# A token-major first norm at the entry of a two-layer decoder step: sums over the free axis before the transposes

## The chip, the cores and the metric

The program runs on one core of a Trainium2 chip. Its engines work side by side and meet through semaphores: PE (TensorE) multiplies and transposes, ACT (ScalarE) and DVE (VectorE) work elementwise, POOL (GpSimd) and SP (SyncE) mostly issue transfers here. The metric is the device time of one execution in microseconds, lower is better.

## What is computed

The reference is one inference step of a decoder trunk for 256 prompt tokens and 8 sample tokens that share all weights. Ahead of the layers stands a layer norm over the 1024 channels of each token, and its result feeds both token mixers of layer 1:

```python
def layer_norm(x, g, b):
    xf = x.astype(jnp.float32)
    mu = jnp.mean(xf, -1, keepdims=True)
    var = jnp.mean(jnp.square(xf - mu), -1, keepdims=True)
    return ((xf - mu) * lax.rsqrt(var + EPS)).astype(x.dtype) * g + b

hp = layer_norm(x_prompt, ln_in_g, ln_in_b)
hs = layer_norm(x_sample, ln_in_g, ln_in_b)
for l in range(DEPTH):
    hp, kv, win, st = trunk_layer(hp, pos_p, None, None, None, p)
    hs, kv, win, st = trunk_layer(hs, pos_s, past, cache_win_kv[:, l], state_gla[:, l], p)
```

A layer holds one wide input projection (queries, keys and values, gates), sparse attention and gated linear attention, two up-projections, an output projection, a norm, a squared-ReLU network of width 4096 and a second norm.

## The kernel before

All activations lie with channels on partitions: hT holds 8 blocks of 128 channels by 264 tokens (256 and 8). Weights come in tiles of 256 columns, 61 a layer, through a ring of four slots wt that SP fills in order; a slot is loaded again when PE has used its tile. Every matmul operand is split in two parts. ACT rounds a tile to whi (split_hi, L1169), DVE subtracts to wlo (split_lo, L1518), and likewise x_hi (L1175) and x_lo (L1524) for activations. PE then makes three products per block of channels: whi with x_hi, whi with x_lo, wlo with x_hi. Results gather in the two banks of acc; the counts acc_ready and acc_done pass a bank between PE and the engine that empties it. The other pairs of banks are tr, sc and o (in the code tb, sc and ob).

Nothing plans the order: each engine has one program in its own order, written out by hand, and waits on counts of the others.

The entry runs once, before the loop over layers. The inputs land in xin, tokens on partitions in three groups (TG: 128, 128 and 8 tokens), in 1024 columns. PE transposes 128-column pieces (L617) and DVE copies them to hT (L1498). Then the mean of each token, which is a sum across partitions and blocks: DVE adds eight blocks to one (add_chunks, L1511: 1056, 528 and 264 columns), PE multiplies with a matrix of ones (L633), ACT scales the sum (L1179), DVE subtracts it (L1531). ACT squares (L1181, L1183), DVE adds again (L1511), PE multiplies with ones again (L635), and ACT makes the inverse root from logarithm and exponential (L1187, L1189). Last, per block: DVE multiplies by scale and inverse root (L1539), ACT adds the offset (L1192) and makes x_hi, DVE makes x_lo. Scale and offset stand in lv, which PE and DVE make out of vecr (L1501).

Between these steps ACT splits weight tiles 0 and 1 (T_Q and T_Q + 1), and DVE subtracts them. The first product on PE is q0 and q1 together, block by block as x_lo comes (split_pair, L691 to L693), from weight tile 0; then q2 and q3 from tile 1 (split_chunk, L677 to L679). ACT's next step is the split of tile 2, into the buffer that tile 0 had, so it waits until q1 is complete:

```python
elif T_Q + 2 <= t < SPLIT_A or t > SPLIT_B + 1:
    act.wait_ge(*tile_used(l, t - 2))
act.wait_ge(*landed(l, t))
```

Behind that split ACT empties q0 and q1, and only then can PE begin q2. POOL loads the layer's small parameters (L529 to L545) once lv is made, since it loads vecr anew.

Of the kernel before, what the change touches and what calls it, by code (L numbers as in the profile page):

```python
# [20 lines left out]
D = 1024  # L21
# [80 lines left out]
def build(nc, A, O):  # L102
# [43 lines left out]
    with ExitStack() as ctx:  # L146
# [154 lines left out]
        sumx, sumq = mu, rs  # L301
        xin = mgT[:, 0:12, :].rearrange("p a b -> p (a b)")[:, 0:3072].rearrange("p (g f) -> p g f", g=3)
# [22 lines left out]
        ini = {n: sem("in_" + n) for n in ("add", "tr", "trc", "sum", "mu", "cen", "sq", "var", "rs", "h", "zero")}  # L325
# [180 lines left out]
        def _(pool):  # L506
# [15 lines left out]
            pool.wait_ge(ini["trc"], 7)  # L522
# [80 lines left out]
            pool.wait_ge(ini["trc"], 13)  # L603
# [6 lines left out]
        def _(pe):  # L610
# [9 lines left out]
            for n in range(6):  # L620
                g, half = n // 2, n % 2
                if n >= 2:
                    pe.wait_ge(ini["trc"], n - 1)
                m = TG[g][1]
                for c in range(4):
                    ins = tr(tb.banks[n % 2][:, 128 * c:128 * c + m], xin[0:m, g, (4 * half + c) * 128:(4 * half + c) * 128 + 128], 0, m)
                ins.then_inc(ini["tr"], 1)
            pe.wait_ge(ini["trc"], 5)
            pe.wait_ge(lnv_in, 32)
            tr(tb.banks[0][:, 0:V_N], vecr[:, :], 0, V_N).then_inc(ini["tr"], 1)  # L630
            pe.wait_ge(ini["trc"], 7)
            pe.wait_ge(ini["add"], 3)
            mm(sc.banks[0][:, 0:NT], ones, sq[:, 0, :], start=True, stop=True).then_inc(ini["sum"], 1)  # L633
            pe.wait_ge(ini["add"], 6)
            mm(sc.banks[1][:, 0:NT], ones, sq[:, 0, :], start=True, stop=True).then_inc(ini["var"], 1)  # L635
# [504 lines left out]
            for n in range(6):  # L1140
                g, half = n // 2, n % 2
                c0, m = TG[g]
                if n >= 2:
                    pe.wait_ge(ini["trc"], 6 + n)
# [6 lines left out]
        def _(act):  # L1151
            A_ = nc.scalar.activation
            act.preload_act_table_set("natural_log_exp_and_others")
            act.sem_inc(acc.done, 2)
            act.sem_inc(sc.done, 2)
            act.sem_inc(ob.done, 2)
# [19 lines left out]

            split_hi(0, T_Q)
            act.wait_ge(ini["sum"], 1)
            A_(mu, sc.banks[0][:, 0:NT], ACT.Copy, scale=1.0 / D).then_inc(ini["mu"], 1)  # L1179
            act.wait_ge(ini["cen"], 1)  # L1180
            A_(sq[:, 0:4, :], hT[:, 0:4, :], ACT.Square).then_inc(ini["sq"], 1)  # L1181
            act.wait_ge(ini["cen"], 2)
            A_(sq[:, 4:8, :], hT[:, 4:8, :], ACT.Square).then_inc(ini["sq"], 1)  # L1183
            split_hi(0, T_Q + 1)
            act.wait_ge(tables_in, 16)
            act.wait_ge(ini["var"], 1)
            A_(rs, sc.banks[1][:, 0:NT], ACT.Ln, scale=1.0 / D, bias=epsc).then_inc(ini["rs"], 1)  # L1187
            act.wait_ge(ini["rs"], 1)
            A_(rs, rs, ACT.Exp, scale=-0.5).then_inc(ini["rs"], 1)  # L1189
            for c in range(KD):  # L1190
                act.wait_ge(ini["cen"], c + 3)
                A_(hT[:, c, :], hT[:, c, :], ACT.Identity, bias=lv[:, 8 + c:9 + c]).then_inc(h_ready.sem, 1)  # L1192
                x_part_hi(0, c)

# [295 lines left out]
        def _(dve):  # L1490
            V = nc.vector
            dve.sem_inc(tb.done, 2)
            dve.sem_inc(mixers_done.sem, 1)
            for n in range(6):
                g, half = n // 2, n % 2
                c0, m = TG[g]
                dve.wait_ge(ini["tr"], n + 1)
                V.tensor_copy(hT[:, 4 * half:4 * half + 4, c0:c0 + m],  # L1498
                              tb.banks[n % 2][:, :].rearrange("p (c t) -> p c t", c=4)[:, :, 0:m]).then_inc(ini["trc"], 1)
            dve.wait_ge(ini["tr"], 7)  # L1500
            V.tensor_copy(lv[:, :], tb.banks[0][:, 0:V_N]).then_inc(ini["trc"], 1)  # L1501

            def bc(a, n):

                return a[:, None, :].to_broadcast([128, n, NT])

# [566 lines left out]
```

## Time and profile before

| | us |
|---|---|
| runs shown (median, lowest, highest of 3) | 1055.88, 1053.91, 1056.93 |
| profiled execution, its own time | 1057.43 |
| its span, first to last instruction | 1055.7 |
| PE busy in the span | 948.2 (90%) |
| DVE busy | 672.9 (64%) |
| ACT busy | 498.6 (47%) |
| POOL busy | 136.2 (13%) |
| mean granted TensorE clock | 0.965 of full |

A busy share is the time in which an engine had an instruction under way. PE's is modelled for pipelined matmuls, so 90% is not 90% of its peak rate. What a stage is worth is read from the waits of that stage.

### The profile page before, as it was taken

To read this page: it belongs to the slowest core of one execution; us is meant where nothing else is said; L and a number is where in the kernel's file an instruction comes from. 1 tells how busy PE (TensorE), PEld (TensorE's weight loads), DVE (VectorE), ACT (ScalarE), POOL (GpSimd) and SP (SyncE) were. 2 spreads that over 40 slices of the span, in tenths; PEclk is the share of its full clock that TensorE was granted. 3 is DMA by queue.
4 is the path that set the end of the run, shared out by engine and by line. 5 is a ranking of instruction groups with operands and counts; after the bars stand their busy time and mean duration, and the time that the engine had idled before them with its cause. 6 is when DMAs were issued, how large, how long until landed. Compare 5 with 4: busy or idle time off the path is not lost.

```text
span 1055.7 us, 18713 instructions
## 1 busy us (share of the span) xinstructions
PE 948.2 (90%) x7551; PEld 873.7 (83%) x7551; DVE 672.9 (64%) x1267; ACT 498.6 (47%) x982; POOL 136.2 (13%) x204
## 2 busy tenths in 40 slices
PE   2898998989897999999979889999889799999993
PEld 1887777877797999999978777887769799999992
DVE  5457668768677776544464766866867676754434
ACT  3432335554556666443453232555456665643432
POOL 5001721000103000001230153200010300000110
PEclk9999998989998999999989999999999899999997
DMA  9485952222343565555747594322235445655521
GB/s 245 117 212 167 217 194 80 82 80 56 110 160 120 163 197 169 191 176 184 186 120 214 158 236 166 108 68 73 75 90 173 142 141 179 194 168 198 166 76 41
DMA packets 159224, 155.55 MB, mean 147 GB/s; under 512 B 21282, under 2 KB 154754, under 8 KB 159074
## 3 DMA queue, kind: packets, MB, share of 16 engines
q1 hardware_dynamic: 155634, 142.44, 46.2%
q0 software_dynamic: 3504, 11.91, 3.7%
q8 instruction: 60, 0.98, 0.4%
q14 instruction: 26, 0.21, 0.1%
HBM read 149.27 MB, written 9.24 MB: 150 GB/s over the span
## 4 chain that ended last, share of the span: by engine, by line
PE 73%; DVE 15%; ACT 4%; issue 3%; SPq 3%; DMA 2%; POOL 0%; ACTq 0%; DVEq 0%
PE acc L677 18%; PE acc L678 18%; PE acc L679 18%; PE tr L617 3%; PE sc L805 3%; PE acc L654 2%; DVE wlo L1518 1%; DVE st L1732 1%; DVE wlo L1563 1%; SPq L450 1%; DMA PS<-in_cache_win_kv 1%; PE sc L850 1%; PE acc L691 1%; DVE PT L1757 1%; PE acc L693 1%
## 5 line engine op out<-in xcount | busy, mean ns | idle before, releaser
L1518 DVE TENSOR_TENSOR wlo<-wt,whi 128x1024 fp32r<-128x1024 f32 x176 | 212.4, 1244 | 111.0 <-ACT whi L1169 109.6
L1169 ACT ACTIVATE whi<-wt 128x1024 fp32r<-128x1024 f32 x176 | 176.7, 1048 | 96.0 <-PE acc L679 72.0
L677 PE MATMUL acc<-big_parts,whi 128*128 128x264 f32 x704 | 200.7, 285 | 1.1 <-DVE wlo L1518 0.7
L678 PE MATMUL acc<-big_parts,whi 128*128 128x264 f32 x704 | 199.6, 283 | 0.0
L679 PE MATMUL acc<-big_parts,wlo 128*128 128x264 f32 x704 | 199.4, 283 | 0.0
L679 PE MATMUL acc<-x_parts,wlo 128*128 128x264 f32 x576 | 167.9, 292 | 0.0
L677 PE MATMUL acc<-h_parts,whi 128*128 128x264 f32 x480 | 136.4, 284 | 1.0 <-DVE wlo L1518 1.0
L678 PE MATMUL acc<-h_parts,whi 128*128 128x264 f32 x480 | 136.0, 283 | 0.0
L679 PE MATMUL acc<-h_parts,wlo 128*128 128x264 f32 x480 | 135.9, 283 | 0.0
L677 PEld LDWEIGHTS acc<-big_parts,whi 128*128 128x128 f32 x704 | 132.6, 188 | 2.3 <-DVE wlo L1518 1.5
L678 PEld LDWEIGHTS acc<-big_parts,whi 128*128 128x128 f32 x704 | 132.6, 188 | 0.1
L679 PEld LDWEIGHTS acc<-big_parts,wlo 128*128 128x128 f32 x704 | 132.0, 188 | 0.0
L679 PEld LDWEIGHTS acc<-x_parts,wlo 128*128 128x128 f32 x576 | 113.2, 197 | 0.0
L677 PE MATMUL acc<-x_parts,h_parts 128*128 128x264 f32 x352 | 108.0, 307 | 4.8 <-DVE wlo L1563 4.8
L678 PE MATMUL acc<-x_parts,h_parts 128*128 128x264 f32 x352 | 103.2, 293 | 0.0
L1206 ACT ACTIVATE onT<-acc 128x264 f32<-128x264 f32 x96 | 37.4, 390 | 126.9 <-PE acc L679 116.0
L677 PEld LDWEIGHTS acc<-h_parts,whi 128*128 128x128 f32 x480 | 90.4, 188 | 1.4 <-DVE wlo L1518 1.4
L678 PEld LDWEIGHTS acc<-h_parts,whi 128*128 128x128 f32 x480 | 90.5, 188 | 0.0
L679 PEld LDWEIGHTS acc<-h_parts,wlo 128*128 128x128 f32 x480 | 90.0, 187 | 0.0
L1206 ACT ACTIVATE BIG<-acc 128x264 f32<-128x264 f32 x68 | 26.2, 388 | 109.2 <-PE acc L679 99.9
L677 PEld LDWEIGHTS acc<-x_parts,h_parts 128*128 128x128 f32 x352 | 69.9, 199 | 7.3 <-DVE wlo L1563 5.7
L1563 DVE TENSOR_TENSOR wlo<-wt,h_parts 128x1024 fp32r<-128x1024 f32 x40 | 48.9, 1227 | 39.6 <-ACT h_parts L1215 39.5
(320 smaller groups left out, 1764.6 us busy)
## 6 DMA issues: line engine op xcount, KB each, us to landing
wt<-in_mlp_w SPq DMA_DIRECT2D x64, 1024.0 KB, 5.3
wt<-in_w_in SPq DMA_DIRECT2D x34, 1024.0 KB, 5.4
wt<-in_w_out SPq DMA_DIRECT2D x8, 1024.0 KB, 5.3
BIG<-in_cache_nsa_kv SPq DMA_DIRECT2D x24, 256.0 KB, 5.1
wt<-in_w_in SPq DMA_DIRECT2D x16, 256.0 KB, 4.5
wt<-in_w_nsa_up SPq DMA_DIRECT2D x16, 256.0 KB, 3.9
wt<-in_w_gla_up SPq DMA_DIRECT2D x8, 512.0 KB, 4.9
out_win_kv_sample<-in_cache_win_kv POOLq DMA_DIRECT2D x2, 2040.0 KB, 12.9
```

The lines of the kernel that those rows point to most:

```text
L450: sp.dma_start(stg[s % 3][64 * pg:64 * pg + 64, :, :], src).then_inc(cache_in[s % 3].sem, 16)
L617: return nc.tensor.transpose(out, in_, cst[p0:p0 + np_, C_ID + p0:C_ID + p0 + np_])
L654: ins = mm(bank[0:m, 0:NT], w(k, n), mv(k), start=(first and k == 0), stop=(last and k == kn - 1))
L677: mm(bank[:, 0:NT], w[0](k0 + k, n), hi(k0 + k), start=(first and k == 0), stop=False)
L678: mm(bank[:, 0:NT], w[0](k0 + k, n), lo(k0 + k), start=False, stop=False)
L679: ins = mm(bank[:, 0:NT], w[1](k0 + k, n), hi(k0 + k), start=False, stop=(last and k == kn - 1))
L691: mm(o, w[0](k, n), hi(k), start=(k == 0), stop=False)
L805: mm(b[:, 0:270], wk, rows, start=(lp == 0), stop=(lp == 15))
L1169: A_(whi[hi_buf(t)][:, 4 * a:4 * a + 4, :], wt[slot_of(l, t)][:, 1024 * a:1024 * a + 1024].rearrange("p (k n) -> p k n", k=4), ACT.Copy).t ...
L1206: A_(dst, acc.bank(name)[0:m, 0:NT], func, **kw).then_inc(acc.done, 1)
L1518: V.tensor_tensor(wlo[slot_of(l, t)][:, 4 * a:4 * a + 4, :], wt[slot_of(l, t)][:, 1024 * a:1024 * a + 1024].rearrange("p (k n) -> p k n", ...
L1563: V.tensor_tensor(wlo[slot_of(l, t)][:, :, cols], wt[slot_of(l, t)][:, :].rearrange("p (k n) -> p k n", k=KD)[:, :, cols], gate_hi(e), ALU ...
```

## The change

The norm is made while tokens lie on partitions, so that sums run along the columns of xin. DVE makes the sum (tensor_reduce), the mean (tensor_scalar on one column) and the centred values (tensor_scalar with the mean as a pointer to one number per partition), group by group. ACT squares with an accumulated sum, and makes the inverse root on one column. DVE multiplies by it (scaled). PE then transposes the finished rows into eight banks of 264 columns, and ACT takes each block straight out of PSUM with scale and offset as pointers and writes hT. The copies, the tree adds, the matmuls with ones and the per-block multiplication on DVE are gone. ACT splits tile 0 after the statistics and tile 1 after the fourth block; DVE subtracts tile 0 after lv and tile 1 after the sixth x_lo. The counts that said at the start that banks are free are now raised where the transposes have been read. Line numbers of the new kernel: statistics L1514 to L1525 on DVE and L1179 to L1183 on ACT, transposes L619, hT L1189, x_hi L1172, x_lo L1509, split_hi L1166, split_lo L1503.

```diff
--- before.py
+++ after.py
@@ -299,6 +299,8 @@
         upb = qT[:, 0:2, :]
         yb, mu, rs, musq = onT[:, 0:2, :], onT[:, 2, :], onT[:, 3, :], onT[:, 0, :]
         sumx, sumq = mu, rs
+        xst = sb("xst", [128, 3, 4])
+        xsq = mgT[:, 12:16, :].rearrange("p a b -> p (a b)")[:, 0:1024]
         xin = mgT[:, 0:12, :].rearrange("p a b -> p (a b)")[:, 0:3072].rearrange("p (g f) -> p g f", g=3)
 
         acc = Banks(acc_plan, sem("acc_ready"), sem("acc_done"), [pb("acc0"), pb("acc1")])
@@ -322,7 +324,7 @@
         gate_in = Steps(sem("gate_in"), 16)
         stored = sem("stored")
 
-        ini = {n: sem("in_" + n) for n in ("add", "tr", "trc", "sum", "mu", "cen", "sq", "var", "rs", "h", "zero")}
+        ini = {n: sem("in_" + n) for n in ("tr", "trc", "sum", "cen", "sq", "var", "rs", "sc", "zero")}
         dve_link = Steps(sem("dve_link"), 0)
         act_link = Steps(sem("act_link"), 0)
         DVE_LINKS, ACT_LINKS = LINKS
@@ -519,7 +521,7 @@
             pool.memset(gates[:, 2, :], 0.0).then_inc(ini["zero"], 1)
 
             pool.wait_ge(ini["zero"], 10)
-            pool.wait_ge(ini["trc"], 7)
+            pool.wait_ge(ini["trc"], 1)
             for l in range(LAYERS):
                 def row(name, pat, **kw):
                     return A[name][bass.ds(l, 1)].rearrange(pat, **kw)
@@ -600,7 +602,7 @@
 
                 chunk_sums(0, res1)
                 chunk_sums(1, res2)
-            pool.wait_ge(ini["trc"], 13)
+            pool.wait_ge(ini["trc"], 7)
             pool.dma_start(O["y_prompt"][0].rearrange("(g p) f -> p g f", p=128), xin[:, 0:2, :]).then_inc(stored, 16)
             pool.dma_start(O["y_sample"].rearrange("s t f -> (s t) f"), xin[0:NS, 2, :]).then_inc(stored, 16)
             pool.wait_ge(stored, 16 * (STORES * LAYERS + 2))
@@ -617,22 +619,20 @@
                 return nc.tensor.transpose(out, in_, cst[p0:p0 + np_, C_ID + p0:C_ID + p0 + np_])
 
 
-            for n in range(6):
-                g, half = n // 2, n % 2
-                if n >= 2:
-                    pe.wait_ge(ini["trc"], n - 1)
-                m = TG[g][1]
-                for c in range(4):
-                    ins = tr(tb.banks[n % 2][:, 128 * c:128 * c + m], xin[0:m, g, (4 * half + c) * 128:(4 * half + c) * 128 + 128], 0, m)
-                ins.then_inc(ini["tr"], 1)
-            pe.wait_ge(ini["trc"], 5)
             pe.wait_ge(lnv_in, 32)
             tr(tb.banks[0][:, 0:V_N], vecr[:, :], 0, V_N).then_inc(ini["tr"], 1)
-            pe.wait_ge(ini["trc"], 7)
-            pe.wait_ge(ini["add"], 3)
-            mm(sc.banks[0][:, 0:NT], ones, sq[:, 0, :], start=True, stop=True).then_inc(ini["sum"], 1)
-            pe.wait_ge(ini["add"], 6)
-            mm(sc.banks[1][:, 0:NT], ones, sq[:, 0, :], start=True, stop=True).then_inc(ini["var"], 1)
+            first = [acc.banks[0], acc.banks[1], ob.banks[0], ob.banks[1], sc.banks[0], sc.banks[1]]
+            for g, (c0, m) in enumerate(TG):
+                pe.wait_ge(ini["sc"], g + 1)
+                for c in range(6):
+                    ins = tr(first[c][:, c0:c0 + m], xin[0:m, g, 128 * c:128 * c + 128], 0, m)
+            ins.then_inc(ini["tr"], 1)
+            for c in range(6, 8):
+                if c == 6:
+                    pe.wait_ge(ini["trc"], 1)
+                for g, (c0, m) in enumerate(TG):
+                    ins = tr(tb.banks[c % 2][:, c0:c0 + m], xin[0:m, g, 128 * c:128 * c + 128], 0, m)
+                ins.then_inc(ini["tr"], 1)
             pe.wait_ge(tables_in, 16)
 
             for l in range(LAYERS):
@@ -1141,7 +1141,7 @@
                 g, half = n // 2, n % 2
                 c0, m = TG[g]
                 if n >= 2:
-                    pe.wait_ge(ini["trc"], 6 + n)
+                    pe.wait_ge(ini["trc"], n)
                 for c in range(4):
                     ins = tr(tb.banks[n % 2][0:m, 128 * c:128 * c + 128], hT[:, 4 * half + c, c0:c0 + m], 0, 128)
                 ins.then_inc(ini["tr"], 1)
@@ -1151,9 +1151,6 @@
         def _(act):
             A_ = nc.scalar.activation
             act.preload_act_table_set("natural_log_exp_and_others")
-            act.sem_inc(acc.done, 2)
-            act.sem_inc(sc.done, 2)
-            act.sem_inc(ob.done, 2)
 
             def split_hi(l, t, halves=(0, 1)):
 
@@ -1174,23 +1171,27 @@
                 act.wait_ge(h_ready.sem, h_ready.at(l, c + 1))
                 A_(x_hi[:, c, :], hT[:, c, :], ACT.Copy).then_inc(x_hi_d.sem, 1)
 
+            act.wait_ge(tables_in, 16)
+            for g, (c0, m) in enumerate(TG):
+                act.wait_ge(ini["cen"], g + 1)
+                if g > 0:
+                    act.wait_ge(ini["sq"], g)
+                A_(xsq[0:m, :], xin[0:m, g, :], ACT.Square, accum_out=xst[0:m, g, 2:3]).then_inc(ini["sq"], 1)
+                act.wait_ge(ini["sq"], g + 1)
+                A_(xst[0:m, g, 3:4], xst[0:m, g, 2:3], ACT.Ln, scale=1.0 / D, bias=epsc[0:m, :]).then_inc(ini["var"], 1)
+                act.wait_ge(ini["var"], g + 1)
+                A_(xst[0:m, g, 3:4], xst[0:m, g, 3:4], ACT.Exp, scale=-0.5).then_inc(ini["rs"], 1)
             split_hi(0, T_Q)
-            act.wait_ge(ini["sum"], 1)
-            A_(mu, sc.banks[0][:, 0:NT], ACT.Copy, scale=1.0 / D).then_inc(ini["mu"], 1)
-            act.wait_ge(ini["cen"], 1)
-            A_(sq[:, 0:4, :], hT[:, 0:4, :], ACT.Square).then_inc(ini["sq"], 1)
-            act.wait_ge(ini["cen"], 2)
-            A_(sq[:, 4:8, :], hT[:, 4:8, :], ACT.Square).then_inc(ini["sq"], 1)
-            split_hi(0, T_Q + 1)
-            act.wait_ge(tables_in, 16)
-            act.wait_ge(ini["var"], 1)
-            A_(rs, sc.banks[1][:, 0:NT], ACT.Ln, scale=1.0 / D, bias=epsc).then_inc(ini["rs"], 1)
-            act.wait_ge(ini["rs"], 1)
-            A_(rs, rs, ACT.Exp, scale=-0.5).then_inc(ini["rs"], 1)
+            first = [acc.banks[0], acc.banks[1], ob.banks[0], ob.banks[1], sc.banks[0], sc.banks[1], tb.banks[0], tb.banks[1]]
+            act.wait_ge(ini["trc"], 1)
             for c in range(KD):
-                act.wait_ge(ini["cen"], c + 3)
-                A_(hT[:, c, :], hT[:, c, :], ACT.Identity, bias=lv[:, 8 + c:9 + c]).then_inc(h_ready.sem, 1)
+                act.wait_ge(ini["tr"], 2 if c < 6 else c - 3)
+                A_(hT[:, c, :], first[c][:, 0:NT], ACT.Identity, scale=lv[:, c:c + 1], bias=lv[:, 8 + c:9 + c]).then_inc(h_ready.sem, 1)
                 x_part_hi(0, c)
+                if c in (1, 3, 5):
+                    act.sem_inc((acc, ob, sc)[c // 2].done, 2)
+                if c == 3:
+                    split_hi(0, T_Q + 1)
 
             for l in range(LAYERS):
                 links = [0]
@@ -1489,27 +1490,11 @@
         @block.vector
         def _(dve):
             V = nc.vector
-            dve.sem_inc(tb.done, 2)
             dve.sem_inc(mixers_done.sem, 1)
-            for n in range(6):
-                g, half = n // 2, n % 2
-                c0, m = TG[g]
-                dve.wait_ge(ini["tr"], n + 1)
-                V.tensor_copy(hT[:, 4 * half:4 * half + 4, c0:c0 + m],
-                              tb.banks[n % 2][:, :].rearrange("p (c t) -> p c t", c=4)[:, :, 0:m]).then_inc(ini["trc"], 1)
-            dve.wait_ge(ini["tr"], 7)
-            V.tensor_copy(lv[:, :], tb.banks[0][:, 0:V_N]).then_inc(ini["trc"], 1)
 
             def bc(a, n):
 
                 return a[:, None, :].to_broadcast([128, n, NT])
-
-            def add_chunks(a, n0):
-
-                for n, half in enumerate((4, 2, 1)):
-                    src = a if n == 0 else sq
-                    V.tensor_tensor(sq[:, 0:half, :], src[:, 0:half, :], src[:, half:2 * half, :], ALU.add).then_inc(ini["add"], 1)
-                    dve.wait_ge(ini["add"], n0 + n + 1)
 
             def split_lo(l, t, halves=(0, 1)):
 
@@ -1523,24 +1508,38 @@
                 dve.wait_ge(x_hi_d.sem, x_hi_d.at(l, c + 1))
                 V.tensor_tensor(x_lo[:, c, :], hT[:, c, :], x_hi[:, c, :], ALU.subtract).then_inc(x_lo_d.sem, 1)
 
-            dve.wait_ge(ini["trc"], 7)
-            add_chunks(hT, 0)
-            split_lo(0, T_Q, (0,))
-            dve.wait_ge(ini["mu"], 1)
-            for c in (0, 4):
-                V.tensor_tensor(hT[:, c:c + 4, :], hT[:, c:c + 4, :], bc(mu, 4), ALU.subtract).then_inc(ini["cen"], 1)
-            split_lo(0, T_Q, (1,))
-            dve.wait_ge(ini["sq"], 2)
-            add_chunks(sq, 3)
-            split_lo(0, T_Q + 1)
-            dve.wait_ge(ini["cen"], 2)
-            dve.wait_ge(ini["rs"], 2)
+            def centre(g):
+
+                m = TG[g][1]
+                V.tensor_reduce(xst[0:m, g, 0:1], xin[0:m, g, :], AX, ALU.add).then_inc(ini["sum"], 1)
+                dve.wait_ge(ini["sum"], 2 * g + 1)
+                V.tensor_scalar(xst[0:m, g, 1:2], xst[0:m, g, 0:1], 1.0 / D, None, ALU.mult).then_inc(ini["sum"], 1)
+                dve.wait_ge(ini["sum"], 2 * g + 2)
+                V.tensor_scalar(xin[0:m, g, :], xin[0:m, g, :], xst[0:m, g, 1:2], None, ALU.subtract).then_inc(ini["cen"], 1)
+
+            def scaled(g):
+
+                m = TG[g][1]
+                dve.wait_ge(ini["cen"], g + 1)
+                dve.wait_ge(ini["rs"], g + 1)
+                V.tensor_scalar(xin[0:m, g, :], xin[0:m, g, :], xst[0:m, g, 3:4], None, ALU.mult).then_inc(ini["sc"], 1)
+
+            dve.wait_ge(x_in, 64)
+            centre(0)
+            centre(1)
+            scaled(0)
+            centre(2)
+            scaled(1)
+            scaled(2)
+            dve.wait_ge(ini["tr"], 1)
+            V.tensor_copy(lv[:, :], tb.banks[0][:, 0:V_N]).then_inc(ini["trc"], 1)
+            split_lo(0, T_Q)
             for c in range(KD):
-                V.scalar_tensor_tensor(hT[:, c, :], hT[:, c, :], lv[:, c:c + 1], rs, ALU.mult, ALU.mult).then_inc(ini["cen"], 1)
-                if c >= 2:
-                    x_part_lo(0, c - 2)
-            x_part_lo(0, 6)
-            x_part_lo(0, 7)
+                x_part_lo(0, c)
+                if c == 5:
+                    split_lo(0, T_Q + 1)
+            dve.wait_ge(h_ready.sem, h_ready.at(0, 8))
+            dve.sem_inc(tb.done, 2)
 
             for l in range(LAYERS):
                 links = [0]
@@ -2010,7 +2009,7 @@
             for n in range(6):
                 g, half = n // 2, n % 2
                 m = TG[g][1]
-                dve.wait_ge(ini["tr"], 8 + n)
+                dve.wait_ge(ini["tr"], 5 + n)
                 V.tensor_copy(xin[0:m, g, 512 * half:512 * half + 512], tb.banks[n % 2][0:m, :]).then_inc(ini["trc"], 1)
 
 
```

How ACT's instructions stand at the entry, from its table load to the first of the blocks; each name is the buffer that is written, after the arrow those that are read, and acc, o, sc and tr are PSUM banks. Before:

```order
L1153 ACT_TABLE_LOAD
L1169 ACTIVATE whi<-wt 128x1024 [waits w_landed0]
L1169 ACTIVATE whi<-wt 128x1024
L1179 ACTIVATE onT<-sc 128x264 [waits in_sum]
L1181 ACTIVATE mgT<-hT 128x1056 [waits in_cen]
L1183 ACTIVATE mgT<-hT 128x1056 [waits in_cen]
L1169 ACTIVATE whi<-wt 128x1024 [waits w_landed1]
L1169 ACTIVATE whi<-wt 128x1024
L1187 ACTIVATE onT<-sc,cst 128x264 [waits in_var,tables_in]
L1189 ACTIVATE onT<-onT 128x264 [waits in_rs]
L1192 ACTIVATE hT<-hT,lv 128x264 [waits in_cen]
L1175 ACTIVATE x_parts<-hT 128x264 [waits h_ready]
```

With the change, the third group's statistics and what follows, to the fifth block:

```order
L1179 ACTIVATE mgT,xst<-mgT 8x1024 [waits in_sq,in_cen]
L1181 ACTIVATE xst<-xst,cst 8x1 [waits in_sq]
L1183 ACTIVATE xst<-xst 8x1 [waits in_var]
L1166 ACTIVATE whi<-wt 128x1024 [waits w_landed0]
L1166 ACTIVATE whi<-wt 128x1024
L1189 ACTIVATE hT<-acc,lv 128x264 [waits in_tr,in_trc]
L1172 ACTIVATE x_parts<-hT 128x264 [waits h_ready]
...
L1172 ACTIVATE x_parts<-hT 128x264 [waits h_ready]
L1166 ACTIVATE whi<-wt 128x1024 [waits w_landed1]
L1166 ACTIVATE whi<-wt 128x1024
L1189 ACTIVATE hT<-sc,lv 128x264 [waits in_tr]
L1172 ACTIVATE x_parts<-hT 128x264 [waits h_ready]
```

Both weight splits have moved: tile 0's from ahead of the statistics to behind them, tile 1's from ahead of the inverse root into the run of blocks.

How DVE's instructions stand with the change, from the third group's sum to the split of tile 2:

```order
L1514 TENSOR_REDUCE xst<-mgT 8x1
L1516 TENSOR_SCALAR xst<-xst 8x1 [waits in_sum]
L1518 TENSOR_SCALAR mgT<-mgT,xst 8x1024 [waits in_sum]
L1525 TENSOR_SCALAR mgT<-mgT,xst 128x1024 [waits in_rs,in_cen]
L1525 TENSOR_SCALAR mgT<-mgT,xst 8x1024 [waits in_rs,in_cen]
L1535 COPY lv<-tr 128x65 [waits in_tr]
L1503 TENSOR_TENSOR wlo<-wt,whi 128x1024 [waits w_hi] x2
L1509 TENSOR_TENSOR x_parts<-hT,x_parts 128x264 [waits x_hi_d] x6
L1503 TENSOR_TENSOR wlo<-wt,whi 128x1024 [waits w_hi] x2
L1509 TENSOR_TENSOR x_parts<-hT,x_parts 128x264 [waits x_hi_d] x2
L1503 TENSOR_TENSOR wlo<-wt,whi 128x1024 [waits h_ready,w_hi]
```

Tile 1's two subtractions now stand between the sixth and the seventh x_lo; before, all tile subtractions of tiles 0 and 1 stood ahead of the first one.

## Rows read from the trace of the kernel before

**Rows 1.** The page's first line: the span of the profiled execution.

```profile
span 1055.7 us, 18713 instructions
```

**Rows 2.** The chain of waits in order of time, 0 to 30: start, length, what.

```profile
2.56 4.86 DMA ptab<-in_page_table
...
23.27 0.44 DVE mgT L1511
...
23.74 2.36 DVE wlo L1518 x2
...
27.68 0.45 DVE x_parts L1524
...
28.26 0.56 PE acc L691
```

**Rows 3.** Instructions in order of time: start, length, engine, line, operation; idle before, releaser.

```profile
13.92 0.94 POOL L529 DMA_DIRECT2D wsm<-in_w_in  x1 [9.23 <-issue]
...
21.11 1.04 ACT L1169 ACTIVATE whi<-wt 128x1024 fp32r<-128x1024 f32 x1
...
26.67 0.51 ACT L1192 ACTIVATE hT<-hT,lv 128x264 f32<-128x264 f32 x1 [0.63 <-DVE hT L1539]
...
27.55 0.50 ACT L1192 ACTIVATE hT<-hT,lv 128x264 f32<-128x264 f32 x1
...
36.66 1.06 ACT L1169 ACTIVATE whi<-wt 128x1024 fp32r<-128x1024 f32 x1 [2.98 <-PE acc L693]
...
39.08 0.36 PE L677 MATMUL acc<-x_parts,whi 128*128 128x264 f32 x1 [2.46 <-DVE wlo L1518]
...
63.90 0.22 PE L617 MATMUL tr<-cst,vecr 65*128 65x65 f32 x1
```

**Rows 4.** DVE's instructions by form, whole span: busy us, mean ns | idle before.

```profile
L1732 DVE TENSOR_REDUCE st<-sc 128x2 f32<-128x512 f32 x16 | 11.1, 692 | 0.6
...
L1732 DVE TENSOR_REDUCE st<-sc 128x2 f32<-128x256 f32 x16 | 6.8, 425 | 0.5
...
L1743 DVE TENSOR_SCALAR PS<-PS,st 128x256 f32<-128x256 f32 x16 | 5.7, 354 | 0.6
...
L1733 DVE TENSOR_SCALAR st<-st 128x2 f32<-128x2 f32 x32 | 5.4, 169 | 1.1
...
L1742 DVE TENSOR_SCALAR PS<-PS,st 128x128 f32<-128x128 f32 x16 | 4.6, 287 | 0.6
```

**Rows 5.** ACT's instructions by form, whole span, same columns.

```profile
L1301 ACT ACTIVATION_READ_ACCUMULATOR PS<-sc,st 128x1 f32 x32 | 6.2, 193 | 0.0
...
L1183 ACT ACTIVATE mgT<-hT 128x1056 f32<-128x1056 f32 x1 | 1.1, 1083 | 0.1
...
L1266 ACT ACTIVATE hb<-sc 128x1 f32<-128x1 f32 x4 | 0.7, 171 | 17.6 <-PE sc L808 17.6
...
L1187 ACT ACTIVATE onT<-sc,cst 128x264 f32<-128x264 f32 x1 | 0.5, 480 | 2.0 <-PE sc L635 2.0
...
L1179 ACT ACTIVATE onT<-sc 128x264 f32<-128x264 f32 x1 | 0.4, 390 | 1.0 <-PE sc L633 1.0
```

**Rows 6.** Stretches: length, then busy (instructions) of PE, PEld, DVE, ACT, POOL; clock, DMA share, GB/s.

```profile
28.20:33.00 4.80, 4.74 (x21) 4.78 (x22) 4.25 (x11) 4.64 (x12) 0.00 (x0) 1.00 0.53 115
33.40:36.30 2.90, 2.90 (x26) 2.90 (x25) 0.43 (x1) 0.28 (x1) 0.00 (x0) 1.00 0.00 0
...
40.10:43.40 3.30, 3.30 (x17) 3.30 (x16) 0.01 (x1) 0.00 (x0) 0.00 (x0) 0.50 0.34 113
```

**Rows 7.** DMA issues to 40 us (KB each, us to landing), and the issue of tile 2.

```profile
Sst<-in_state_gla POOLq DMA_DIRECT2D x4, 256.0 KB, 8.0
...
cst<-in_consts SPq DMA_DIRECT2D x1, 686.5 KB, 6.3
...
15.08 1.15 SPq L433 DMA_DIRECT2D wt<-in_w_in  x1
...
wt<-in_w_in SPq DMA_DIRECT2D x1, 1024.0 KB, 8.6
```

## The prediction

> **What bounds the kernel now.** I read the page first: a span of 1055.7 us [rows 1], the profiled run's own time being 1057.43, so 1.7 us lie around the span. That run is 1.55 above the median of 1055.88; I make the sum on its timeline and take the saving off the median. Then the chain of waits from the start, then the order of time on ACT and DVE there, then the prices of single forms in the whole run, last the granted clock and the landings.
>
> The chain of waits shows that until 28.26 nothing of the first projection can begin: the inputs land at 2.56 + 4.86 = 7.42, and the chain goes through the first norm on DVE, ACT and PE before the first L691 matmul [rows 2]. These 20.8 us stand in series with everything. The next stop matters as much: ACT may split weight tile 2 only when q0 and q1 are complete, at 36.66 [rows 3]. ACT's work there, the evacuations, SP's reload of tile 0's slot and all later layers follow from it in unchanged code. So I predict the time of this one event; what it moves is what the kernel gains, unless something later takes it back.
>
> **The change part by part.** *Removed*: the transposes of raw x with six copies, two rounds of tree adds on DVE, two matmuls with the ones matrix, the broadcast subtract, and eight scalar_tensor_tensor on DVE. All lay on the chain; I do not credit them one by one, since the new chain is built up from 7.5.
>
> *DVE statistics.* tensor_reduce costs 0.692 at 512 columns and 0.425 at 256, so 1.04 ns a column and 1.23 at 1024 [rows 4]. A tensor_scalar with a pointer costs 0.354 at 256 and 0.287 at 128: 0.52 ns a column, 0.75 at 1024 [rows 4]. The tiny one is 0.17 [rows 4]. Rows of 1024 are not in the trace; the slope is taken beyond its ends. Until the centred third group there are three reduces (3.69), three tiny ones (0.51), three subtractions and scaled(0) (3.00), and ten gaps. Gaps are 0.03: an add started at 23.27, took 0.44, and the dependent next operation began at 23.74 [rows 2]. Sum 7.5 from 7.5: 15.0. The group of eight rows costs as much as a full one, since columns are what is paid.
>
> A rule speaks against such a chain. The Trainium skill, "VectorE: DVE Perf Modes", section "The DRAIN you can't avoid", says a flush of about the operation's length less 266 ns follows every DVE operation. Laid on top of the durations it would add about 0.95 to each reduce and 0.5 to each long tensor_scalar, some 5 us, and by it the saving would be gone. The 0.03 gap shows that the durations hold it here, so the sum stands without it and I give it no chance of its own.
>
> *ACT statistics.* Square of 1024 columns: 1.05 from 1.083 at 1056; the accumulator read after it 0.19; Ln and Exp of one column about 0.26 and 0.19, from 0.171 for a one-column copy [rows 5], 0.09 for the pointer bias (next paragraph) and a little for SBUF; with waits 1.9 in all. Groups 0 and 1 hide under DVE's next group; the third does not: 15.0 + 1.9 = 16.9. The tables that ACT now waits for were issued right behind the page table (2.56 [rows 2]) and took 6.3 [rows 7], so about 9.1, before the first Square at 9.75. ACT then splits tile 0, which used to lie under the norm: 2.0, until 18.95. Meanwhile DVE scales the third group (to 17.7), PE transposes it (about 1 us) and DVE copies lv; all are done when ACT is.
>
> *The chain per 128 channels.* Before, ACT started a channel block every 0.88 (26.67, 27.55) [rows 3]; DVE's two operations set almost the same pace. Now ACT alone makes hT from PSUM, with pointer scale and pointer bias. A PSUM read costs 0.390 without a pointer, 0.480 with one [rows 5]; no row has two, so between 0.48 and, twice the step, 0.57. I take 0.57, the same step again, and so a period of 0.97. The first x_lo ended 1.46 after its ACT start (26.67 to 27.68 + 0.45) [rows 2, 3], now 1.55. acc.done is raised only after block 1, at 18.95 + 2 x 0.97 = 20.9; both halves of tile 0's wlo are ready by 20.4. **PE starts at 21.0 instead of 28.26.**
>
> *What gives part of that back.* Tile 1's split now stands inside the chain: 2.0 on ACT after block 3 (22.85 to 24.85) and 2.36 on DVE after x_lo(5) [rows 2]. It has data: in the old run ACT worked on tile 1 from 21.11 [rows 3]. Blocks 4 and 5 start at 24.85 and 25.8; x_lo(5) ends at 27.4; DVE's split ends at 29.75; x_lo(6) and x_lo(7) end at 30.2 and 30.65. PE, at 0.23 a matmul in the old start and 0.11 to 0.12 later [rows 6], has done block 5 by about 28.2 and pauses for 2 us. Blocks 6 and 7 are twelve matmuls: the last starts near 31.6. q0 and q1 used to run on without such a pause; now the last block is bound by DVE. With the same 0.3 to ACT, the event comes at 31.95 instead of 36.66: **4.7 us earlier.**
>
> *Others, costed at nothing.* POOL's seventeen loads of layer 0 wait for lv and start at 17.9 instead of 13.92 [rows 3]; the first reader, PE's transposition of vecr, stood at 63.90 [rows 3] and will stand near 59. The issues took some ten us and the last landing 8.0 [rows 7], so they end near 36 and the cover is over 20 us. If that cover went, at most the 4 us of delay would show. Tile 2 was issued at 15.08 and took 8.6: about 24 [rows 7], well ahead of 31.95, and POOL's later start only clears its way. SP's queue is unchanged. The transposes land in the banks acc, ob, sc and tr; ACT raises the done counts of the first three after its reads and DVE that of tr at the end. Only acc's has a waiter near by, and it is in the sum.
>
> *The sum.* -4.7 on the profiled run, 1052.7; off the median, 1051.2. The unknowns: a free second pointer would give 6 x 0.09 = 0.5 more (5.2), over the six blocks ahead of DVE's split; PE staying at half rate over the twelve last matmuls costs 12 x 0.11 = 1.3 (3.4). The forecast's own range is thus 1050.7 to 1052.5. A measurement of this kernel tells about 0.3% from no change, 3.2 us.
>
> **The rivals.** *The clock does not come back.* The old run granted 0.50 between 40.1 and 43.4, after PE had stood until 39.08 for 2.5 us; the first 4.8 us read 1.00, yet 21 matmuls took 4.80 there and 26 took 2.90 later, so I read its start at 1.2 GHz by the spacing and the rest at 2.4 [rows 3, 6]. Now PE has two pauses in a row, 2 us before block 6 and 2.5 before q2. If the 60 matmuls of blocks 6 and 7, q2 and q3 all run at half rate, that is 60 x 0.11 = 6.6 less the 3.3 us stretch's 1.6 that was paid already: 5.0 lost, 1056.2, no change. For it speaks that there are more pauses than before. Against it: the old 0.50 stretch ended after 3.3 us of matmuls, and the new work between pauses is as dense. Chance 0.12. [...]
>
> *The same, carried on: slower.* It decides where half rate outlasts q3: the next 48 matmuls (kv0, kv1) at 0.11 cost 5.3, which gives 1061. Every matmul past some 45 beyond the old stretch turns the gain into a loss. The old run came back after 3.3 us; it would take a stay at half rate of three times that. Chance 0.05.
>
> *tensor_scalar over 1024 columns at the reduce's slope.* Four lie before the third Square; at 1.04 ns a column each costs 0.47 more, 1.9 together: 1053.1, a saving of 2.8 and so no change that can be told. The two pointer rows with their halved slope speak against. Chance 0.07.
>
> *Given back later.* If q2 to kv3 meets a transfer that does not move with the event, up to all of it goes: 1055.9. For it: POOL's loads now end some 4 us later and meet SP's tile 4. Against: every SP load is released by PE's progress, and DMA stood at 0.00 from 33.4 to 36.3 [rows 6]. Chance 0.07. That the change does not do what it says, with hT still waiting for a broadcast mean or variance, I give 0.01 (no change): the instruction order shows none left.
>
> **How the numbers follow.** The forecast has 0.68: 1051.2. No change sums to 0.12 + 0.07 + 0.07 + 0.01 = 0.27; slower 0.05. The three runs of before spread 3 us, so 1 to 1.5 us stand beyond each end: below, 1050.7 less 1.5 gives 1049.2; above, the range takes in the tensor_scalar case and most of the no-change cases, up to 1055.9. What it leaves out is the slower case and the upper part of the first rival.
>
> **What would show it.** Right: reduces of 1.23 and tensor_scalars of 0.75; the third Exp at 16.9; first L691 near 21; a pause of PE of 2 us inside q0 and q1, ended by x_parts after DVE's split of tile 1; ACT's split of tile 2 near 31.9; after that, the same distances as before. Wrong: tensor_scalars of 1.2 (third Exp near 18.8); an x_lo pace of ACT other than 0.97; a 0.50 clock beyond q3; or an event at 32 whose lead is smaller at the first gate chunk or at the layer's end.

## The result, and the profile after

The changed kernel took 1049.11 us in the median of 6 runs (1048.26 to 1051.81) against 1055.66 for the kernel before on the same chip: a ratio of 0.9942, 95% interval 0.9928 to 0.9956, so 6.1 us less (4.6 to 7.6). The ratio is taken over all the runs; the two medians by themselves differ by 6.55. Measured again beside the later experiments it took 1050.76 (12 runs) against 1055.18: 0.9961 (0.9948 to 0.9973), 4.1 us less. Forecast were 4.7 us less, 1051.2, with 1049.2 to 1055.9 as the range: the first median lies 0.1 below its lower end, the second inside, and both ratios are more than 0.3% below 1 (0.58% and 0.39%; the interval of the second begins at 0.27%).

The page of the changed kernel, which answers to [rows 1]:

```profile
span 1046.9 us, 18704 instructions
```

The span fell by 8.8 us, more than the medians: the profiled run of before (1057.43) lay 1.8 above its median and this one (1048.67) 0.4 below. So the steps are read from the entry, where each stands by itself. First the landing, from the chain of waits; it stood at 2.56 + 4.86 before [rows 2]:

```profile
2.56 4.45 DMA ptab<-in_page_table
```

Then the entry in order of time (start, length, engine, line, operation; in brackets the idle time before and what ended it), which answers to [rows 3]:

```profile
7.03 1.22 DVE L1514 TENSOR_REDUCE xst<-mgT 128x1 f32<-128x1024 f32 x1 [7.03 <-DMA ptab<-in_page_table]
8.28 0.15 DVE L1516 TENSOR_SCALAR xst<-xst 128x1 f32<-128x1 f32 x1
8.47 0.75 DVE L1518 TENSOR_SCALAR mgT<-mgT,xst 128x1024 f32<-128x1024 f32 x1
...
14.10 1.06 ACT L1179 ACTIVATE mgT<-mgT 8x1024 f32<-8x1024 f32 x1 [1.02 <-DVE mgT L1518]
...
15.61 0.20 ACT L1183 ACTIVATE xst<-xst 8x1 f32<-8x1 f32 x1
15.71 1.04 ACT L1166 ACTIVATE whi<-wt 128x1024 fp32r<-128x1024 f32 x1
...
17.61 0.57 ACT L1189 ACTIVATE hT<-acc,lv 128x264 f32<-128x264 f32 x1
...
18.54 0.56 ACT L1189 ACTIVATE hT<-acc,lv 128x264 f32<-128x264 f32 x1
...
19.64 0.56 PE L691 MATMUL acc<-x_parts,whi 128*128 128x264 f32 x1 [0.48 <-DVE x_parts L1509]
...
21.29 1.04 ACT L1166 ACTIVATE whi<-wt 128x1024 fp32r<-128x1024 f32 x1
...
25.15 0.43 DVE L1509 TENSOR_TENSOR x_parts<-hT,x_parts 128x264 fp32r<-128x264 f32 x1 [0.48 <-ACT x_parts L1172]
25.50 2.35 DVE L1503 TENSOR_TENSOR wlo<-wt,whi 128x1024 fp32r<-128x1024 f32 x2
27.77 0.42 DVE L1509 TENSOR_TENSOR x_parts<-hT,x_parts 128x264 fp32r<-128x264 f32 x1
...
28.25 0.39 PE L691 MATMUL acc<-x_parts,whi 128*128 128x264 f32 x1 [1.62 <-DVE x_parts L1509]
...
30.01 1.06 ACT L1166 ACTIVATE whi<-wt 128x1024 fp32r<-128x1024 f32 x1 [3.06 <-PE acc L693]
...
32.44 0.36 PE L677 MATMUL acc<-x_parts,whi 128*128 128x264 f32 x1 [2.46 <-DVE wlo L1503]
```

Read it by the bracket. The first sum starts with the last input, so nothing stands between landing and statistics. The third Square waited 1.02 for DVE: ACT is not the bound of the statistics, DVE is, until the third group. The first matmul comes at 19.64 instead of 28.26, 8.6 earlier. Then PE waited 1.62 for x_parts at 28.25, right behind DVE's subtraction for tile 1 (25.50, 2.35 long): that is the place where part of the lead goes back. The release of tile 2 comes at 30.01 instead of 36.66, 6.65 earlier, and q2 at 32.44 instead of 39.08, with the same 2.46 of waiting. There the bracket must not be taken at its word: it names DVE's subtraction for tile 2, but in the run below that empties q0 and q1 first, q2 starts at 29.98 and that subtraction only at 31.18. What q2 waits for is the bank of acc that ACT empties behind its split.

The stretches (length, then busy time with count of PE, PEld, DVE, ACT and POOL, clock, DMA share, GB/s), which answer to [rows 6]:

```profile
19.64:22.40 2.76, 2.76 (x12) 2.76 (x13) 1.25 (x3) 2.70 (x6) 2.76 (x7) 1.00 1.12 346
...
33.00:36.10 3.10, 3.10 (x16) 3.10 (x16) 0.46 (x1) 0.00 (x0) 0.00 (x0) 0.50 0.52 179
```

PE began again at 0.23 a matmul (12 in 2.76), and one stretch of 3.1 us at 0.50 stands behind the pause ahead of q2, as before; it did not outlast q3.

The lead is still there at the end of layer 1. ACT's last emptying of acc in it by the same line (the 98th) started 6.80 earlier; the old kernel's stands first:

```profile
524.60 0.39 ACT L1206 ACTIVATE onT<-acc 128x264 f32<-128x264 f32 x1 [2.51 <-PE acc L679]
...
517.80 0.39 ACT L1207 ACTIVATE onT<-acc 128x264 f32<-128x264 f32 x1 [2.51 <-PE acc L679]
```

### The profile page after: what moved, and what is told of

The parts are those of the page before. It is cut to its first block, busy times and chain, and to the rows that moved or that the text cites. A ratio compares the mean times of both kernels' runs of the same rounds, so it can differ in the third digit from the quotient of the medians.

```text
span 1046.9 us, 18704 instructions
## 1 busy us (share of the span) xinstructions
PE 945.0 (90%) x7547; PEld 871.6 (83%) x7547; DVE 664.8 (63%) x1257; ACT 500.3 (48%) x989; POOL 136.3 (13%) x204
## 4 chain that ended last, share of the span: by engine, by line
PE 72%; DVE 17%; ACT 5%; issue 3%; DMA 1%; SPq 1%; POOL 0%; ACTq 0%; DVEq 0%
PE acc L677 18%; PE acc L678 18%; PE acc L679 18%; PE sc L805 3%; PE acc L654 2%; PE tr L619 2%; DVE st L1731 1%; DVE wlo L1562 1%; DVE wlo L1503 1%; ACT whi L1166 1%; PE sc L850 1%; DVE BIG L1633 1%; DVE sc L1730 1%; DVE hT L1972 1%; PE acc L691 1%
## 5 line engine op out<-in xcount | busy, mean ns | idle before, releaser
L1503 DVE TENSOR_TENSOR wlo<-wt,whi 128x1024 fp32r<-128x1024 f32 x176 | 212.3, 1244 | 109.8 <-ACT whi L1166 108.3
L1166 ACT ACTIVATE whi<-wt 128x1024 fp32r<-128x1024 f32 x176 | 176.7, 1048 | 83.8 <-PE acc L679 72.0
## 6 DMA issues: line engine op xcount, KB each, us to landing
out_win_kv_sample<-in_cache_win_kv POOLq DMA_DIRECT2D x2, 2040.0 KB, 12.8
```

What stands on the lines that cost most here:

```text
L1166: A_(whi[hi_buf(t)][:, 4 * a:4 * a + 4, :], wt[slot_of(l, t)][:, 1024 * a:1024 * a + 1024].rearrange("p (k n) -> p k n", k=4), ACT.Copy).t ...
L1503: V.tensor_tensor(wlo[slot_of(l, t)][:, 4 * a:4 * a + 4, :], wt[slot_of(l, t)][:, 1024 * a:1024 * a + 1024].rearrange("p (k n) -> p k n", ...
```

## The experiments

The theory: the entry's chain sets the release of tile 2, and what moves that moves the whole kernel one to one. Each run's ratio is to the kernel before on the same chip; 0.1% is 1.06 us. The first four runs form one set; the other four, the second measurement of the changed kernel among them, form another. Where a line of a trace is shown, its form is that of the list above.

**Four more sums on DVE ahead of the third group's own**: a known delay on the chain. (xst is widened by four columns to hold the results.)

```diff
+            for i in range(4):
+                V.tensor_reduce(xst[0:NS, 2, 4 + i:5 + i], xin[0:NS, 2, :], AX, ALU.add)
             centre(2)
```

> The changed kernel with four more sums of 1024 columns on DVE ahead of the third group's own (results unused). My theory, that the entry's chain sets the release of weight tile 2 and that this event moves the whole kernel one to one: each sum costs 1.20 us, the third Exp moves from 15.6 to 20.4, ACT's split of tile 2 from 30.0 to 34.8, and the time from 1049.1 to 1053.9 (+4.8). Rival, that part of a shift at the entry is taken up later (a transfer or a stage that does not move with it): the event moves by 4.8, the time by clearly less, +2.4 or below.

```profile
20.37 0.20 ACT L1183 ACTIVATE xst<-xst 8x1 f32<-8x1 f32 x1
...
34.77 1.06 ACT L1166 ACTIVATE whi<-wt 128x1024 fp32r<-128x1024 f32 x1 [3.06 <-PE acc L693]
```

Both events came where they were expected, 20.4 and 34.8, in part by luck: the inputs landed 0.27 later than in the changed kernel's profile, and the four sums, which do not wait for one another, took 4.58 and not 4.8. From the landing the release moved by 4.49. The time was 1053.94, ratio 0.9990 (0.9977 to 1.0004): 4.8 above the changed kernel's first median and 3.2 above its second. The rival's bound of 2.4 is passed by both, though the second difference, with its interval, does not exclude it; that the shift is carried to its last tenth is not shown by this run alone.

**Tile 1 split last**, on ACT behind the eighth block and on DVE behind the eighth x_lo.

```diff
@@ ACT
-                if c == 3:
-                    split_hi(0, T_Q + 1)
+            split_hi(0, T_Q + 1)
@@ DVE
-                if c == 5:
-                    split_lo(0, T_Q + 1)
+            split_lo(0, T_Q + 1)
```

> The changed kernel with tile 1's split on ACT after the eighth block and its subtraction on DVE after the eighth x_lo. My theory, that the split standing inside the run of blocks is what gives 2 us back: x_lo(7) ends near 25.5 instead of 28.5, PE runs q0 and q1 without the pauses of 0.6 and 1.6, the split of tile 2 comes at about 27.1 instead of 30.0, and the time falls by 2.9 to 1046.2. Rival, that PE itself is the bound there (it stays at half rate, or waits for tile 1's low part before q2): the event gains less than 1 us, or q2 starts no earlier, and the time stays within 1 us of 1049.1.

```profile
27.90 1.06 ACT L1166 ACTIVATE whi<-wt 128x1024 fp32r<-128x1024 f32 x1 [0.99 <-PE acc L693]
```

And its stretches:

```profile
19.60:24.30 4.70, 4.70 (x21) 4.70 (x22) 2.29 (x6) 4.54 (x11) 4.70 (x11) 1.00 1.11 276
24.40:27.50 3.10, 3.10 (x27) 3.10 (x27) 2.10 (x4) 2.48 (x4) 3.10 (x5) 1.00 0.86 232
```

The pauses inside q0 and q1 are gone and the release came 2.1 earlier, not 2.9; the time was 1047.23, ratio 0.9922 (0.9903 to 0.9941). So the split inside the blocks did cost 2 us, and the missing 0.8 is PE's own: 21 matmuls at 0.22 until 24.3, where the changed kernel had left that spacing at 22.4. Nine or so matmuls at 0.1 more make the 0.8. How long that spacing lasts differs between executions of one kernel, though (the changed kernel's second profile left it at 23.8), so the 0.8 belongs to this execution. The rival is right in that PE is the bound once the split is out of the way.

**q0 and q1 emptied before tile 2's split**, in both layers.

```diff
-                split_hi(l, T_Q + 2)
                 for i, (name, dst) in enumerate(chunks):
                     evac(name, dst)
+                    if i == 1:
+                        split_hi(l, T_Q + 2)
```

> The changed kernel with ACT emptying q0 and q1 before it splits tile 2, in both layers. My theory, that behind the event the start of q2 hangs on the emptied bank alone: the event stays at 30.0 (the emptying takes its place), q2 starts near 30.5 instead of 32.4, the same 2.0 us come once more in layer 2, and the time falls by 4.0 to 1045.1; if the stretch at 0.50 granted clock behind the pause goes too, up to 1.6 more in each layer. Rival, that tile 2's low part becomes the next bound (its split starts 0.65 later): kv0 waits and the time stays within 1 us of 1049.1.

```profile
29.45 0.39 ACT L1207 ACTIVATE BIG<-acc 128x264 f32<-128x264 f32 x1 [2.69 <-PE acc L693]
...
29.98 0.36 PE L677 MATMUL acc<-x_parts,whi 128*128 128x264 f32 x1 [0.21 <-ACT BIG L1207]
...
31.18 2.36 DVE L1504 TENSOR_TENSOR wlo<-wt,whi 128x1024 fp32r<-128x1024 f32 x2 [2.83 <-ACT whi L1166]
...
31.00:36.00 5.00, 5.00 (x44) 5.00 (x43) 2.36 (x2) 1.48 (x3) 0.00 (x0) 1.00 0.67 210
```

q2 waited 0.21 instead of 2.46, and the stretch at 0.50 is not there (44 matmuls in 5.00 us, the last line, from the stretches). kv0 did not wait for tile 2. In layer 2 the wait shrank likewise (q2's first matmul, in the changed kernel and then here):

```profile
536.92 0.36 PE L677 MATMUL acc<-x_parts,whi 128*128 128x264 f32 x1 [2.46 <-DVE wlo L1503]
...
529.93 0.36 PE L677 MATMUL acc<-x_parts,whi 128*128 128x264 f32 x1 [0.21 <-DVE wlo L1504]
```

The time was 1042.29, ratio 0.9870 (0.9847 to 0.9893): 6.8 us below the changed kernel's first median and 8.5 below its second, the upper case of what was expected or more. Over all ten profiles, the seven in which ACT splits tile 2 first wait 2.46 ahead of q2 in both layers; all seven have a stretch at 0.50 there in layer 2 and five in layer 1. The three in which it empties first have none in either.

**The first group scaled after the third is centred.**

```diff
-            scaled(0)
             centre(2)
+            scaled(0)
             scaled(1)
```

> The changed kernel with DVE scaling the first group after the third group is centred instead of before its sum. My theory, that the chain of the statistics runs through DVE to the third Square: that Square starts 0.7 earlier (13.4 instead of 14.1), the scaling hides under ACT's third group, and the event comes at 29.3, the time at 1048.4. Rival, that PE's transposition of the first group then comes too late or that DVE's two scalings do not fit under ACT's 1.7 us: Square earlier, but ACT's first block no earlier than 17.6 and the time unchanged.

```profile
13.58 1.06 ACT L1179 ACTIVATE mgT<-mgT 8x1024 f32<-8x1024 f32 x1 [0.36 <-DVE mgT L1518]
...
15.20 1.04 ACT L1166 ACTIVATE whi<-wt 128x1024 fp32r<-128x1024 f32 x1
...
17.92 0.57 ACT L1189 ACTIVATE hT<-acc,lv 128x264 f32<-128x264 f32 x1 [0.74 <-PE sc L619]
...
30.32 1.06 ACT L1166 ACTIVATE whi<-wt 128x1024 fp32r<-128x1024 f32 x1 [3.06 <-PE acc L693]
```

The rival held. The Square came earlier, but ACT then waited 0.74 for PE's transpositions, which now all stood behind the late scaling; the first block came no earlier than 17.6. The time was 1049.83, ratio 0.9947 (0.9928 to 0.9967), between the two medians of the changed kernel. Its order of DVE was right: transposing the first group early is what hides PE.

**The changed kernel once more.**

> The changed kernel once more, on the chip of the three runs below. My theory, that the whole gain is the earlier release of tile 2: 6.5 us below the kernel before, release at 30.0 give or take the landing of the inputs. Rival, that about 2 us of the profiled difference arise in layer 2 by the change: a ratio that gives over 8 us.

The release stood at 30.03 and the ratio at 0.9961 (0.9948 to 0.9973), far from the 8 us of the rival. So the 2 us by which the profiled lead grows in layer 2 (6.98 at ACT's 102nd emptying, 9.13 at the 117th) are not the change's; they belong to the one execution of before that was profiled. The two later profiles with the old norm gain as much or nearly as much on it between the same two emptyings, 2.2 (order only) and 1.5 (emptying first). Six of the changed kernel's runs gave 6.1 and twelve 4.1; the intervals, 4.6 to 7.6 and 2.8 to 5.5, overlap, and why the two sets differ by 2 us is not settled.

**The old norm with the new places of the weight splits.** On ACT, tile 0's split stands behind the inverse root and tile 1's behind the fourth block; on DVE, tile 0's subtraction stands behind the second block's scaling and tile 1's ahead of x_lo(6). The lines that are added, without those that are taken out at the old places:

```diff
@@ ACT
+            split_hi(0, T_Q)
             for c in range(KD):
...
+                if c == 3:
+                    split_hi(0, T_Q + 1)
@@ DVE
+                if c == 1:
+                    split_lo(0, T_Q)
...
+            split_lo(0, T_Q + 1)
             x_part_lo(0, 6)
```

> The kernel before with the weight splits in the places that the changed kernel gives them (tile 0 behind the inverse root, tile 1 behind the fourth block on ACT and ahead of x_lo(6) on DVE) and the old norm. My theory, that the splits lay in waits of the old norm and their place earned nothing, the shorter statistics everything: the inverse root still ready at 26.0, tile 0's split then 2.0 in series, PE's start near 30.4, the release of tile 2 near 40.7 instead of 36.7, the time 4 us above the kernel before. Rival, that taking the splits out of the norm earned part of the gain: the inverse root clearly before 26.0 and the time no higher than the kernel before.

```profile
24.96 0.42 ACT L1187 ACTIVATE onT<-onT 128x264 f32<-128x264 f32 x1
...
29.62 0.56 PE L691 MATMUL acc<-x_parts,whi 128*128 128x264 f32 x1 [5.27 <-DVE x_parts L1525]
...
39.53 1.06 ACT L1169 ACTIVATE whi<-wt 128x1024 fp32r<-128x1024 f32 x1 [3.19 <-PE acc L693]
```

The time was 1059.10, ratio 1.0044 (1.0028 to 1.0060): slower, the release 2.9 later than in the old kernel, 3.3 from the landing. The inverse root was ready at 25.4, not 26.0, of which 0.47 is an earlier landing. So the order of the splits earned nothing; it costs 3, and the shorter norm pays for that too: from 39.53 to 30.01.

**Both edits on the changed kernel** (tile 1 last, q0 and q1 emptied first).

> The changed kernel with both edits, tile 1 split last and q0 and q1 emptied before tile 2's split. My theory: the release near 27.7, q2 near 28.5 when tile 1's low part is done (32.4 in the changed kernel), no stretch at 0.50 behind it, and layer 2 as in the run with the emptying alone: 1040.2, that is 2 us below that run. Rival, that tile 1's low part now bounds q2 so late that the first edit is lost: 1042.3, the same as with the emptying alone.

```profile
28.11 0.39 ACT L1206 ACTIVATE BIG<-acc 128x264 f32<-128x264 f32 x1 [1.22 <-PE acc L693]
...
28.65 0.36 PE L677 MATMUL acc<-x_parts,whi 128*128 128x264 f32 x1 [0.22 <-ACT BIG L1206]
```

q2 began 1.3 before that of the run with the emptying alone, bound by the emptied bank and not by tile 1's low part. The time was 1041.07, ratio 0.9879 (0.9861 to 0.9897), against 0.9870 there: whether the first edit still adds anything can't be told from these intervals. In the two profiles its lead of 1.3 is gone by the end of layer 1, where the last emptying starts at 512.97 here and at 513.00 there; so here an earlier event was not carried on one to one, and what took it back is not settled. Against the changed kernel of the same set (0.9961) this version is 8.7 us faster.

**The old kernel with the emptying first.**

> The kernel before with q0 and q1 emptied before tile 2's split in both layers, the rest old. My theory, that this edit and the norm's change are separate terms which add: 7 us below the kernel before (1048.4), q2 starting 2.4 us earlier and no stretch at 0.50 behind it in either layer. Rival, that the edit pays only beside the new norm, whose q0 and q1 run with pauses: 4 us or less (1051.4 or more), the stretch at 0.50 staying.

```profile
36.80 0.36 PE L677 MATMUL acc<-x_parts,whi 128*128 128x264 f32 x1 [0.22 <-ACT BIG L1206]
...
37.00:43.70 6.70, 6.70 (x57) 6.70 (x57) 2.36 (x2) 3.13 (x6) 0.00 (x0) 1.00 0.51 159
```

The time was 1048.64, ratio 0.9935 (0.9919 to 0.9950), 6.9 us less (5.3 to 8.5), with no stretch at 0.50. With the new norm the same edit was worth 7.6 by the first measurement of the changed kernel and 9.6 by the second. So it does not need the new norm, and within these intervals the two add.

**One to one.** Five kernels differ only ahead of the release. The table gives, in us against the old kernel, how far the release and the last emptying of layer 1 moved, each taken from the landing in its own profile, and how far the time moved by the ratio.

| kernel | release | end of layer 1 | time |
|---|---|---|---|
| order only | +3.34 | +2.48 | +4.6 |
| four more sums | -1.75 | -2.31 | -1.1 |
| scaled later | -6.07 | -7.51 | -5.6 |
| the change, first and second | -6.24, -6.26 | -6.39, -6.40 | -6.1, -4.1 |
| tile 1 last | -8.31 | -8.18 | -8.2 |

The times have half-intervals of 1.3 to 2.0. Over the 11.65 us from the last release to the earliest the times span 12.8. That supports one to one; only the second measurement of the change, 2.8 to 5.5 less, falls short of its 6.26. By the profiles alone, 10.66 of the 11.65 are left at the end of layer 1, and single kernels stray from their release by up to 1.4.

## Why the prediction came out

*What bounds the entry, and that the release of tile 2 carries it on*: right, and shown by the five kernels. The lead at the end of layer 1 is no smaller than at the release (6.80 and 6.65). The rival that later stages take the gain back is out: half of a shift lost is excluded over the range from -8.31 to +3.34; a tenth is not.

*The sum of DVE's statistics*: right in its prices (1.22, 0.15 and 0.75 measured, 1.23, 0.17 and 0.75 forecast), so the rival with tensor_scalar at the reduce's slope is out. Mis-sized was the seam, the gap or overlap between neighbours. The 0.03 between dependent operations held (7.03 + 1.22, then 8.28), but operations that do not wait for the one ahead start 0.08 before it ends (8.47 + 0.75 is 9.22, the next sum began at 9.14). From landing to the third Exp's end I had 9.4; it took 8.8.

*The rule on the flush behind every DVE operation* (the Trainium skill, "VectorE: DVE Perf Modes", "The DRAIN you can't avoid"): laid on top of the durations it would, by the prediction's estimate, have left nothing gained. The runs gained 4.1 to 6.1, and the 8.28 behind 8.25 again leaves no room for a flush behind the duration.

*ACT's split of tile 0 and the blocks*: two pointers cost 0.57, as forecast. The period was 0.93 and then 0.92, not 0.97. The forecast had put a whole pointer's 0.09 on the old period of 0.88, but ACT's instruction grew only from 0.50 (out of SBUF, with one pointer) to 0.56, and the old pace behind the first block was 0.86, from 27.55 to this line of the old kernel:

```profile
28.41 0.50 ACT L1192 ACTIVATE hT<-hT,lv 128x264 f32<-128x264 f32 x1
```

Splits that follow other work on ACT cost 1.9, not 2.0: there too, independent neighbours overlap, by 0.1. The sum was 0.25 too long up to the first block and 0.48 from there to x_lo(5).

*What gives part back*: right in place and mechanism; x_parts ended the wait behind the split of tile 1, as forecast, but the pause was 1.62, not 2, with a smaller one of 0.61 two blocks earlier (at 24.72), behind ACT's half of that split. In the second profile the smaller one is missing, since PE was still at 0.22 a matmul until 23.8, and the release stood where it was. DVE's stretch was 0.29 shorter, PE's end 0.17 longer.

These pieces, -0.62, -0.25, -0.48, -0.29 and +0.17, are the whole error of the sum: the release came 23.0 after the landing instead of 24.45. The other 0.4 to 0.5 of the 6.65 is the landing, 7.01 against 7.42. It lay between 6.83 and 7.42 in all ten profiles, at 6.95 and 7.19 in two with the old norm, so it is not the change's.

*The clock rival*: the stretch at 0.50 came back behind q2's pause, no longer than before; blocks 6 and 7 ran at full rate. Neither form of it happened. *Costed at nothing*: nothing in the entry waited for POOL's loads or for tile 2, and the loads' first reader, PE's transposition of vecr at 57.26, did not wait either; q2 kept its 2.46.

So the mechanism was right, and the term that was mis-sized is the chain up to the release, 4.7 by the sum and 6.24 from the landing. The low end of the range was too tight: its 1050.7 took the pointers as the only way down and left out the seams, which along the whole chain make about 1 of the missing 1.5 us. That the second measurement, 4.1 less, lies near the forecast of 4.7 does not bear the sum out: its release stood at 30.03 too, so that nearness is luck.

## What to carry to other kernels

Find the event in unchanged code that the changed part releases, and predict the time of that event; prices of single operations come from the trace, but count the seams too, since independent neighbours overlapped by 0.08 us on DVE and 0.1 on ACT, and along this chain that was about a microsecond. A step that gives a chain work which used to lie in its waits (here the weight splits) hands back part of what the chain saved. And look at what is queued ahead of the release's successor: changing two orders on ACT and DVE, with no arithmetic touched, took another 8.7 us off, where the new norm had taken 4.1 in the same set, and most or all of it came from the emptying alone.

## What was not expected of the hardware

The stretch at 0.50 behind a pause is not fixed by the program. The changed kernel's second profile ran 32 matmuls in 3.9 us right after q2's pause, at a granted 1.00, where the first ran 16 in 3.1 at 0.50 with the same pause of 2.46 before it. The run with the first group scaled later has that pause and no such stretch either. The second profile was no faster for it (1049.81 against 1048.67): ACT emptied q2 1.5 us earlier there (35.63 against 37.15), but at the end of layer 1 nothing of that was left (517.83 against 517.80). Its stretch behind the pause:

```profile
32.40:36.30 3.90, 3.84 (x32) 3.88 (x33) 1.08 (x1) 0.58 (x2) 0.00 (x0) 1.00 0.59 202
```

Likewise the first stay at 0.23 a matmul lasted 4.8 us in the old kernel, 2.8 and 4.1 in the changed one's two profiles and 4.7 with tile 1 last, though the last three begin alike at 19.6 to 19.7. A microsecond or two at a point of this kernel hangs on where these fall.

And the clock column is not to be trusted at the start of a program. It reads 1.00 for each of these first stays. In the order-only run, whose first matmuls have the same 0.22 (24 in 5.28 us), it reads 0.50:

```profile
29.62:34.90 5.28, 5.28 (x24) 5.28 (x25) 3.59 (x10) 5.15 (x11) 0.00 (x0) 0.50 0.10 21
```

So there it is the spacing that tells which of the two rates PE had, 1.2 or 2.4 GHz, as the prediction read it.
